# Expert weights in an MoE layer: own slots for four units of every second expert, and another order of refills

### Which function is being tuned?

```python
def moe_ffn(xn, w_router, b_router, w1, b1, w2, b2):
    logits = (xt @ w_router).astype(jnp.float32) + b_router.astype(jnp.float32)
    top_v, top_i = lax.top_k(logits, TOP_K)
    gates = jax.nn.softmax(top_v, axis=-1)
    ...
    def expert_block(args):
        xb, e = args
        hcat = xb @ w1[e] + b1[e]                        # [1024, 2048] per expert
        glu = jnp.minimum(hcat[:, 0::2], SWIGLU_LIMIT)
        lin = jnp.clip(hcat[:, 1::2], -SWIGLU_LIMIT, SWIGLU_LIMIT)
        act = glu * jax.nn.sigmoid(SWIGLU_ALPHA * glu) * (lin + 1.0)
        return act @ w2[e] + b2[e]                       # [1024, 1024] per expert
    ...
out = rmsnorm(h + moe, ln_f_g)
```

### What does the change do?

Units 0 to 3 of w1 of odd experts get slots of their own, so that w1 has twelve slots: 0 to 7 of `expert_ring`, of which 4 to 7 serve all experts, and four new ones (two new 1 MiB buffers, one made of pbuf and some mask buffers, and `hn`). Units 0 and 1 of expert 1 are loaded at pieces 12 and 16 of the front, unit 2 after the ranking, and unit 3 where `hn` was loaded before; GpSimd's copy is gone. SyncE refills slots in the order in which PE frees them: units 0 to 3 of expert x+2, units 4 to 7 of expert x+1, and w2 of expert x+2. Biases and the last gain are loaded through SyncE's queue, and the memory that is kept for GpSimd's descriptors is cut to 512.

```diff
+OWN = 4
...
+        spare = sb("spare", [P, 2, UNIT])
...
-        pbuf = sb("pbuf", [P, 1536])
+        late_slot = sb("late_slot", [P, UNIT])
+        pbuf = late_slot[:, 0:1536]
...
+        odd_up = [spare[:, 0, :], spare[:, 1, :], late_slot[:, :], hn[:, :, :].rearrange("p t d -> p (t d)")]
...
-            def load_up(e, u):
-                sp.dma_start(expert_ring[:, u, :], w1[0, e, u * P:(u + 1) * P, :]).then_inc(expert_loaded[u], 16)
+            def load_up(e, odd, u):
+                own = odd and u < OWN
+                sp.dma_start(odd_up[u] if own else expert_ring[:, u, :], w1[0, e, u * P:(u + 1) * P, :]
+                             ).then_inc(odd_up_loaded[u] if own else expert_loaded[u], 16)
...
+                if w in (3 * RING, 4 * RING):
+                    load_up(1, 1, w // RING - 3)
...
+            for done in lo_ready:
+                sp.wait_ge(done, len(PIECES))
+            for copy in range(4):
+                rows = slice(copy * NE, (copy + 1) * NE)
+                sp.dma_start(bias_f[rows, 0:2 * D], b1[0]).then_inc(bias_loaded, 16)
+                sp.dma_start(bias_f[rows, 2 * D:3 * D], b2[0]).then_inc(bias_loaded, 16)
             sp.wait_ge(xs_done, XH)
             load_down(1, 1, 0)
             load_down(1, 1, 1)
...
             sp.wait_ge(router_done, 1)
             load_down(1, 1, 3)
+            sp.wait_ge(ranked, 1)
+            load_up(1, 1, 2)
             for t in range(TT):
                 sp.wait_ge(part_ready[t], 2)
                 sp.wait_ge(rest_ready[t], 2)
-
-            sp.dma_start(hn[:, :, :].rearrange("p t d -> p (t d)"), w1[0, 1, 0:P, :]).then_inc(early_loaded, 16)
-            for u in range(1, 8):
-                sp.wait_ge(up_used, u + 1)
-                load_up(1, u)
-
-            def load_pair(pair, order):
-
-                for odd, matrix in order:
-                    e = pair * 2 + (2 + odd)
-                    if matrix == "w1":
-                        for u in range(8):
-                            sp.wait_ge(up_used, pair * 16 + (8 * (1 + odd) + u + 1))
-                            load_up(e, u)
+            load_up(1, 1, 3)
+
+            def refill_up(x, odd, first, last):
+
+
+                for u in range(first, last):
+                    sp.wait_ge(up_used, x * 8 + (u + 1))
+                    if u < OWN:
+                        load_up(x + 2, odd, u)
                     else:
-                        for v in range(4):
-                            sp.wait_ge(down_used, pair * 8 + (4 * odd + v + 1))
-                            load_down(e, odd, v)
-
-
-            with sp.Fori(0, NE // 4) as pair:
-                load_pair(pair, ((0, "w2"), (0, "w1"), (1, "w2"), (1, "w1")))
-            with sp.Fori(NE // 4, NE // 2 - 1) as pair:
-                load_pair(pair, ((0, "w1"), (0, "w2"), (1, "w1"), (1, "w2")))
+                        load_up(x + 1, 1 - odd, u)
+
+            def refill_down(x, odd):
+                for v in range(4):
+                    sp.wait_ge(down_used, x * 4 + (v + 1))
+                    load_down(x + 2, odd, v)
+
+            with sp.Fori(0, NE // 2 - 2) as pair:
+                for odd in range(2):
+                    refill_up(pair * 2 + odd, odd, 0, 8)
+                    refill_down(pair * 2 + odd, odd)
+            refill_up(NE - 4, 0, 0, 8)
+            refill_down(NE - 4, 0)
+            refill_up(NE - 3, 1, 0, 8)
+            refill_up(NE - 2, 0, OWN, 8)
+            refill_down(NE - 3, 1)
+            sp.wait_ge(bias_split, 5)
+            sp.dma_start(lnf, ln_f_g.partition_broadcast(P)).then_inc(lnf_loaded, 16)
...
-            for copy in range(4):
-                rows = slice(copy * NE, (copy + 1) * NE)
-                pool.dma_start(bias_f[rows, 0:2 * D], b1[0]).then_inc(bias_loaded, 16)
-                pool.dma_start(bias_f[rows, 2 * D:3 * D], b2[0]).then_inc(bias_loaded, 16)
...
-            pool.wait_ge(bias_split, 5)
-            pool.dma_start(lnf, ln_f_g.partition_broadcast(P)).then_inc(lnf_loaded, 16)
-
-            pool.wait_ge(early_loaded, 16)
-            pool.wait_ge(up_used, 1)
-            nc.gpsimd.tensor_copy(expert_ring[:, 0, :], hn[:, :, :].rearrange("p t d -> p (t d)")).then_inc(
-                expert_loaded[0], 16)
...
-            def up_unit(src, k):
+            def up_unit(odd, src, k):
+                unit = odd_up[k] if odd and k < OWN else expert_ring[:, k, :]
...
-                                                expert_ring[:, k, j * 1024 + c * GW:j * 1024 + (c + 1) * GW],
+                                                unit[:, j * 1024 + c * GW:j * 1024 + (c + 1) * GW],
...
-            def wait_up_unit(e, k):
-                pe.wait_ge(expert_loaded[k], e * 16 + 16)
+            def wait_up_unit(pair, odd, e, k):
+                if k < OWN:
+                    pe.wait_ge(odd_up_loaded[k] if odd else expert_loaded[k], pair * 16 + 16)
+                else:
+                    pe.wait_ge(expert_loaded[k], e * 16 + 16)
...
-    nc = _bacc.Bacc("TRN2", target_bir_lowering=False, num_devices=1)
+    nc = _bacc.Bacc("TRN2", target_bir_lowering=False, num_devices=1, dynamic_dma_scratch_size=512)
```

More of the change, by code:

```diff
@@ L157, in build @@
         ident = sb("ident", [P, P])
-        before = sb("before", [P, P])
-        cmask = sb("cmask", [P, 3, P])
+        before = late_slot[:, 1536:1536 + P]
+        cmask = late_slot[:, 1536 + P:UNIT].rearrange("p (n t) -> p n t", n=3)
         iota_i = factor[1][:, 0:2 * P].rearrange("p (n t) -> p n t", n=2).bitcast(I32)
@@ L247, in build @@
         expert_loaded = [sem(f"expert_loaded{s}") for s in range(EXPERT_UNITS)]
-        early_loaded = sem("early_loaded")
+        odd_up_loaded = [sem(f"odd_up_loaded{u}") for u in range(OWN)]
         odd_loaded = [sem(f"odd_loaded{v}") for v in range(4)]
@@ L394, in _ @@
                 if 0 <= ahead < 8:
-                    load_up(0, ahead)
+                    load_up(0, 0, ahead)
                 elif 8 <= ahead < 10:
@@ L494, in _ @@
                      rest_ready[t], 2)
-            pool.wait_ge(bias_split, 5)
-            pool.dma_start(lnf, ln_f_g.partition_broadcast(P)).then_inc(lnf_loaded, 16)
-            pool.wait_ge(early_loaded, 16)
-            pool.wait_ge(up_used, 1)
-            nc.gpsimd.tensor_copy(expert_ring[:, 0, :], hn[:, :, :].rearrange("p t d -> p (t d)")).then_inc(
-                expert_loaded[0], 16)
-            pool.wait_ge(expert_loaded[0], 32)
-            pool.wait_ge(bias_loaded, 8 * 16)
-            pool.wait_ge(lnf_loaded, 16)
         @block.scalar
@@ L1640, in further_blocks @@
                             for k in range(KC):
-                                wait_up_unit(e, k)
-                                up_unit(xgT_more, k)
+                                wait_up_unit(pair, odd, e, k)
+                                up_unit(odd, xgT_more, k)
                             pe.wait_ge(b_pick_ready, e + 1)
@@ L1672, in _ @@
                     for k in range(KC):
-                        wait_up_unit(e, k)
-                        up_unit(xgT, k).then_inc(up_used, 1)
+                        wait_up_unit(pair, odd, e, k)
+                        up_unit(odd, xgT, k).then_inc(up_used, 1)
                     pe.wait_ge(bias_split, 5)
```

### What does the profiler show before the change?

One profiled execution on the slowest core, in us unless ns is written; L12 is line 12 of the kernel. 1 busy time (PEld: TensorE's weight loads), 2 busy tenths in 40 slices (PEclk: granted clock), 3 DMA queues, 4 the chain that ended last, 5 costly groups with the idle time before them and its releaser, 6 DMA issues.

```text
span 1243.2 us, 18640 instructions
## 1 busy us (share of the span) xinstructions
PE 1138.0 (92%) x7117; PEld 548.9 (44%) x7119; DVE 392.2 (32%) x789; ACT 261.2 (21%) x387; POOL 121.1 (10%) x102
## 2 busy tenths in 40 slices
PE   6899999896999999999998989999999999999996
PEld 6888887884333433333333333334333333333332
DVE  7786955436311212111111111112111212111113
ACT  7465435545200101110000000001000111000002
POOL 4443234442000000000000000000000000000000
PEclk9999999998999999999999999999999999999999
DMA  6554334977999999999999999999999999999995
GB/s 218 162 152 136 103 119 129 358 270 209 402 421 422 421 422 422 422 422 421 422 421 422 422 422 421 422 422 422 422 422 422 422 422 422 422 422 422 422 422 224
DMA packets 76759, 444.17 MB, mean 357 GB/s; under 512 B 8716, under 2 KB 8760, under 8 KB 27448
## 3 DMA queue, kind: packets, MB, share of 16 engines
q1 hardware_dynamic: 76200, 441.65, 88.1%
q0 software_dynamic: 528, 2.10, 0.7%
HBM read 442.67 MB, written 1.05 MB: 357 GB/s over the span
## 4 chain that ended last, share of the span: by engine, by line
PE 49%; DMA 26%; SPq 13%; DVE 7%; ACT 2%; issue 2%; DVEq 0%; ACTq 0%
DMA expert_ring<-in_w_dram 25%; PE ps L1579 15%; SPq L369 13%; PE ps L1604 11%; PE ps L1276 11%; PE ps L1613 3%; PE ps L1564 3%; PE ps L1363 1%; ACT front_ring L761 1%; DVE w_lo L801 1%; PE ps L1588 1%; PE ps L1523 1%; PE ps L1572 1%; PE ps L1480 1%; PE ps L1455 1%
## 5 line engine op out<-in xcount | busy, mean ns | idle before, releaser
L1579 PE MATMUL ps<-expert_ring,front_ring 128*64 128x512 f32 x2048 | 474.7, 603 | 54.9 <-DMA expert_ring<-in_w_dram 48.9
L1579 PEld LDWEIGHTS ps<-expert_ring,front_ring 128*64 128x64 f32 x2048 | 135.7, 137 | 371.1 <-issue 215.0
L1221 DVE TENSOR_SCALAR front_ring<-ps 128x512 f32<-128x512 f32 x32 | 22.1, 692 | 441.0 <-PE ps L1523 441.0
L759 ACT ACTIVATE front_ring<-front_ring 128x512 f32<-128x512 f32 x32 | 20.1, 629 | 477.4 <-DVE front_ring L1221 477.4
L475 POOL TENSOR_TENSOR w_lo<-front_ring,w_hi 128x512 fp32r<-128x512 f32 x68 | 103.0, 1519 | 167.7 <-ACT w_hi L538 167.7
L1604 PE MATMUL ps<-expert_ring,front_ring 128*64 128x512 f32 x512 | 113.4, 596 | 2.1
L1235 DVE CAST front_ring<-bias_rows 128x64 bf16 x32 | 6.3, 196 | 248.6 <-PE ps L1604 248.6
L538 ACT ACTIVATE w_hi<-front_ring 128x1024 fp32r<-128x1024 f32 x68 | 71.0, 1052 | 52.6 <-PE ps L1276 50.3
L1276 PE MATMUL ps<-A_hi,w_hi 128*128 128x256 f32 x192 | 57.5, 299 | 11.8 <-DVE A_lo L794 6.8
L1604 PEld LDWEIGHTS ps<-expert_ring,front_ring 128*64 128x64 f32 x512 | 36.6, 137 | 69.5 <-issue 69.5
L801 DVE TENSOR_TENSOR w_lo<-front_ring,w_hi 128x512 fp32r<-128x512 f32 x68 | 54.9, 820 | 35.6 <-ACT w_hi L538 35.3
(11 more groups left out here) (249 smaller groups left out, 1217.2 us busy)
## 6 DMA issues: line engine op xcount, KB each, us to landing
expert_ring<-in_w_dram SPq DMA_DIRECT2D x319, 1024.0 KB, 25.9
KxT<-in_w_dram SPq DMA_DIRECT2D x16, 1024.0 KB, 23.1
qxT<-in_w_dram SPq DMA_DIRECT2D x16, 1024.0 KB, 23.9
Vx<-in_w_dram SPq DMA_DIRECT2D x16, 1024.0 KB, 24.7
hnT<-in_w_dram SPq DMA_DIRECT2D x16, 1024.0 KB, 25.5
front_ring<-in_w_in_dram SPq DMA_DIRECT2D x28, 512.0 KB, 3.8
front_ring<-in_wkv_x_dram SPq DMA_DIRECT2D x16, 512.0 KB, 3.8
front_ring<-in_w_out_dram SPq DMA_DIRECT2D x8, 512.0 KB, 3.8
```

The costliest lines, as they stand in the source:

```text
L759: nc.scalar.activation(sig, glu, ACT.Sigmoid, scale=ALPHA).then_inc(sig_ready, 1)
L1221: nc.vector.tensor_scalar_min(as_banks(glu), h_pair[:, :, :, 0], LIMIT).then_inc(glu_ready, 1)
L1579: last = nc.tensor.matmul(ps[64 * j:64 * j + 64, 4 + c, :], src[:, k, :], expert_ring[:, k, j * 1024 + c * GW:j * 1024 + (c + 1) * GW], st ...
```

### What were the times without the change?

| | |
|---|---|
| time, median of 3 runs (lowest to highest) | 1247.45 us (1247.05 to 1249.66) |
| the profiled execution's own time | 1244.92 us |
| its span | 1243.2 us |
| granted TensorE clock, mean over the span | 0.989 |
| busy: PE / PEld / DVE / ACT / POOL | 92% / 44% / 32% / 21% / 10% |
| HBM read | 442.67 MB |

### What was expected?

Transfers bound the kernel from about 310 us: 1218.1 - 4 x 2.485 - 7.5 - 2.5 = 1198.2 us for the last wait, plus 51.5 us, gives span 1249.7, time 1254.0. Predicted 1253.5 us, range 1246.5 to 1258.

### Did it help?

Change in run time: +0.69%.

| | before | after |
|---|---|---|
| time, median | 1248.56 us (4 runs, 1247.05 to 1250.42) | 1257.31 us (4 runs, 1256.5 to 1258.32) |
| ratio to before, 95% interval | | 1.0069 [1.0055, 1.0083] |
| span of the profiled execution | 1243.2 us | 1254.8 us |
| last wait of PE for weights ends | 1218.1 us | 1203.2 us |
| from there to the end | 25.1 us | 51.6 us |

The change makes the kernel 8.75 us slower. The profiled execution of the kernel before lies at the low end of its kind: its span is 1243.2 us, and twenty further executions of the same kernel had spans from 1243.6 to 1249.3 us. That is most of why the pair lies further apart than the medians.

A forecast was written before the change was run, and what follows sets the result against it.

The forecast's parts named there:

- sign: Whole kernel: slower by over 0.2%, chance 0.68; the span ends 6.5 us later than before.
- main term: End of the loop: PE's last wait, for unit 7 of expert 30, ends at 1198.2 us with 51.5 us behind it.
- start of the stream: Loop entry: first refill waits for one used unit instead of two, so it comes some 2.5 us earlier.
- count of the units behind the last wait: End of the stream: eight units behind unit 7 of expert 30, namely units 4 to 7 and second matrix of expert 31.
- DMA bounds the loop: From about 310 us: transfers at 422 GB/s, 2.485 us a unit, 29.8 us an expert, against 26.51 us of PE.
- What comes behind the last wait: End of the loop: rest of the unit and one whole PE round, 1.9 + 26.5 + 23.1 = 51.5 us.
- The length of the stream: Expert loop: 20 of 384 units instead of 17 issued ahead of the first released one; three units, 7.5 us saved.
- early loads of units 0 and 1 of expert 1: Front: the two early units fall into stages with idle DMA; counted as nothing.
- The way to the other side: End of the loop: PE isn't starved on expert 30's units 4 to 7; 10 us come through, 1237.5 us; faster 0.17.

### Why was the prediction right in its sign and main term, and wrong in the start of the stream?

**Forecast and result.** The forecast was 1253.5 us with a range of 1246.5 to 1258, and the measured 1257.31 us lies close to its upper end. The forecast stood on a kernel before of 1247.45 us; a fourth run moved that median to 1248.56.

**The main cause.** The kernel is slower because of the order in which slots are refilled. The new slots, the early loads and the biases don't make it slower than the kernel before. With nothing but the order in the second half of the loop turned to the order of use, the changed kernel took 1240.57 us instead of 1257.31, and became faster than the kernel before (ratio 0.9934). In the changed order an expert's units 4 to 7 go behind its own second matrix and behind units 0 to 3 of the next expert, though PE needs them first. (The prediction gave the second matrix to the next expert as well; its count of the units behind the last wait, eight, holds all the same.) PE's last wait for weights then ends at 1203.2 us, for expert 30, with 51.6 us of work behind it; in the kernel before it ends at 1218.1 us, for expert 31, with 25.1 us behind it. That is 26.5 us more work behind a wait that ends 14.9 us earlier: 11.6 us between the two profiled spans (1254.8 and 1243.2), 8.75 us between the medians.

**DMA bounds the loop.** The prediction said so, with 2.485 us for a unit and 29.8 us an expert. The trace after agrees: 422 GB/s from 700 to 1000 us, and waits for expert units that end at 1173.4 and 1203.2, 29.8 us apart. The Trainium skill's page "DMA: Bandwidth & Descriptors", section "Bandwidth", has each core at about 358 GB/s when both cores of a pair stream, and 425 GB/s for a transfer of 16 MB with the pair's other core idle; this kernel on one core moves 422, in line with the second figure.

**What comes behind the last wait.** The prediction reckoned 1.9 + 26.5 + 23.1 = 51.5 us behind the last wait for expert 30. Measured: 1254.8 - 1203.2 = 51.6. This term was right, and it is why the sign was: whoever counts only the units of the stream sees 7.5 us saved and misses a whole PE round of 26.4 us that is no longer hidden behind transfers.

**The length of the stream.** Three units fewer behind the first refill, 7.5 us: with the order of use put in, the last wait ends 4.4 us earlier than before although the first refill goes out 4.25 us later. From first refill to last wait that is 8.6 us less, where three units make 7.5. So the saving is real; it only doesn't show through an order that ends in the wrong place.

**The start of the stream was mis-sized.** The prediction took the entry into the loop as unchanged and the first refill as 2.5 us earlier, since it waits for one used unit instead of two. It was 4.3 us later: 314.37 against 310.08 us. The front's last run of 30 matmuls started 3.5 us later (281.67 against 278.16), the pause ahead of the first up was 2.3 us longer (3.96 against 1.70), and only 1.5 us came back, as one unit took 3.87 us where two had taken 5.39. The longer pause belongs to the change: with units 2 and 3 of expert 1 not loaded at the entry it was 2.02 us. The stream later made up for some of this: the last wait ended at 1203.2, where 1198.2 was forecast, 5.0 us late. The spans were thus further apart (11.6 us) than the forecast 6.5. The medians are 8.75 us apart: the traced execution of the kernel before took 1244.92 us, against a median of 1248.56, so part of the 11.6 us is that execution and not the change.

**Whether the 3.5 us of the front are the change's stays open.** The start of the front's last run of matmuls in the traces of the kernel before, of the changed one, and of the changed one with only a swap at the end of the loop:

```profile
278.16 6.83 PE ps L1276 x30
...
281.67 6.83 PE ps L1283 x30
...
278.35 6.83 PE ps L1284 x30
```

The third kernel has the same early loads and the same queue for the biases, and starts 0.2 us from the kernel before: so the change can run without the delay. But two other variants of the changed kernel started that run at 281.31 and 281.26 us, and the kernel before with the biases alone moved at 280.21. It goes with the granted clock (the third number from the end) between 100 and 240 us, here before and after:

```profile
100.00:200.00 100.00, 96.37 (x720) 83.89 (x719) 75.76 (x134) 45.69 (x68) 29.65 (x22) 1.00 0.37 112
200.00:240.00 40.00, 35.34 (x214) 31.60 (x213) 18.76 (x28) 20.01 (x30) 18.50 (x12) 0.96 0.71 258
...
100.00:200.00 100.00, 96.34 (x713) 83.62 (x712) 75.25 (x132) 44.45 (x67) 29.18 (x22) 0.98 0.34 111
200.00:240.00 40.00, 35.31 (x194) 31.23 (x193) 20.22 (x30) 18.66 (x29) 17.19 (x11) 0.91 0.65 242
```

The two early traces have 1.00 and 0.96 there, the four late ones 0.98 and 0.91, that is, more time at the lower of the two levels. The kernel before scatters too: twenty executions of it had mean clocks from 0.990 to 0.983 and spans from 1243.6 to 1249.3 us. One trace of the kernel before can't tell whether the change makes the slower front more frequent. Moving the biases alone gave a ratio of 1.0005 [0.9994, 1.0017], at most 2.1 us. The prediction also counted nothing for the early loads of units 0 and 1 of expert 1; no run took them out alone, so that zero is not shown.

**The way to the other side.** It was that PE isn't starved on units 4 to 7 of expert 30. The trace shows that it is, one expert after the other. And it is not enough to mend the last expert: with units 4 to 7 of expert 30 merely moved ahead of units 0 to 3 of expert 31 the kernel took 1252.93 us, only 4.4 us less, since the wait for expert 29 ended at 1172.5 us with two rounds and the tail (78.0 us) behind it. The end is the latest of several such sums, one for each expert.

### What carries over to other kernels?

In a stream of weights that is bound by DMA, find PE's last wait and add what stands behind it; the end is the latest such sum over all tiles, so what more slots or early loads gain can be lost if the last tile that PE waits for has much work behind it. The order in which slots come free is not the order in which they are needed: go over to the order of use before the stream ends. Here that was done for the second half of the loop; no run used it from the start, so whether the first half needs the other order is not shown. In an edit of the order, work out the sum for each of the last tiles, not for the last one alone: here the swap for expert 30 left that of expert 29.

### What did the runs show of the hardware that was not expected?

PE pauses before the first matmul of the expert loop, with no wait that the profile shows, and the pause goes with what the DMA engines carry. In the chain of waits it was 1.70 us in the kernel before, 2.41 us there with the biases alone on SyncE's queue, and 2.02 us in the changed kernel with units 2 and 3 of expert 1 held back; the DMA engines carried at most 0.02 MB during these pauses. It was 3.92 to 4.33 us in the three kernels that had both units on their way, with 0.94 to 1.00 MB in the pause. The transfers during the pause, first in the kernel before (302.99 to 304.69 us) and then in the changed one (306.54 to 310.50 us):

```profile
DMA packets 0, 0.00 MB, mean 0 GB/s; under 512 B 0, under 2 KB 0, under 8 KB 0
...
DMA packets 134, 0.95 MB, mean 240 GB/s; under 512 B 19, under 2 KB 19, under 8 KB 19
...
q1 hardware_dynamic: 133, 0.93, 56.8%
q8 instruction: 1, 0.02, 1.5%
```

The last row is a packet of the instruction queue. Every trace has one such packet shortly ahead of the loop. The table gives, in us, when the gather ahead of the loop starts, when the packet starts, and when the loop's first matmul does:

| | gather | packet | first matmul | gather to packet | packet to matmul |
|---|---|---|---|---|---|
| before | 299.53 | 301.95 | 304.69 | 2.4 | 2.7 |
| before, biases alone moved | 301.61 | 304.60 | 307.48 | 3.0 | 2.9 |
| changed, units 2 and 3 held back | 302.67 | 305.30 | 308.15 | 2.6 | 2.9 |
| changed | 303.08 | 307.80 | 310.50 | 4.7 | 2.7 |
| changed, swap at the end | 299.73 | 304.25 | 307.11 | 4.5 | 2.9 |
| changed, order of use | 302.71 | 307.75 | 310.50 | 5.0 | 2.8 |

The matmul follows the packet by 2.7 to 2.9 us in all six. What grows is the time until the packet starts: 2.4 to 3.0 us with the two units out of the way, 4.5 to 5.0 us with them in the queues.

By the Trainium skill's page "Runtime: NRT & Kernel Launch", section "Instruction fetch mechanics", a taken branch out of the resident instruction pages has to wait for a DMA of the target page. The rows agree with that, as the first matmul keeps its distance to the packet and the packet starts later while weights are in transfer. That the pause is this fetch is an inference: the rows don't say for which engine the packet is, and no run here removed the fetch itself.
